# A third of the retention's value tiles scaled and written by VectorE instead of ScalarE

## The edit

Tiles 2, 5, 8 and 11 (all in bank 7) are taken out of ScalarE's program and put into VectorE's, each at a fixed place among the steps of the softmax. The arithmetic and the order of TensorE's work are the same; TensorE now waits for the freed banks of all three column blocks of a chunk before it reads its values.

```diff
                     if hh == 0:
-                        t.wait_ge(*empty(("vv", g, 2, c)))
+                        for vb in range(3):
+                            t.wait_ge(*empty(("vv", g, vb, c)))
...
+                def value(g, i):
+                    vb, c = i // NCH, i % NCH
+                    b = N.full(("vv", g, vb, c))[0]
+                    v.wait_ge(*full(("vv", g, vb, c)))
+                    for h, lo, hi in v_pieces(vb):
+                        ins = v.tensor_scalar(out=Vb[:, c, lo:hi], in0=bank(b)[:, lo - 512 * vb:hi - 512 * vb],
+                                              scalar1=zs[:, h:h + 1], scalar2=None, op0=ALU.mult)
+                    ins.then_inc(s_free[b], 1)
...  VectorE's order in layer0
                     maximum(0, g, 0)
+                    value(g, 2)
                     maximum(0, g, 1)
                     normalise(0, g, 0)
                     prob_in(0, g, 0)
+                    value(g, 5)
                     maximum(0, g, 2)
                     normalise(0, g, 1)
                     prob_in(0, g, 1)
                     maximum(0, g, 3)
                     normalise(0, g, 2)
+                    value(g, 8)
                     prob_in(0, g, 2)
                     normalise(0, g, 3)
+                    value(g, 11)
                     prob_in(0, g, 3)
...  ScalarE's order in layer0
                     exps(0, g, 0)
-                    value(g, 2)
                     value(g, 3)
                     exps(0, g, 1)
                     value(g, 4)
-                    value(g, 5)
                     value(g, 6)
                     exps(0, g, 2)
                     value(g, 7)
-                    value(g, 8)
                     exps(0, g, 3)
                     value(g, 9)
                     value(g, 10)
-                    value(g, 11)
```

## What the kernel has to compute

```python
h = rmsnorm(x, norm_pre_g[0])                       # x: (16, 2048, 1024)
q, k, v, xq, gate = split(h @ ret_w_in)             # widths 1024, 1024, 1536, 512, 2048
# retention, per chunk of 128 tokens and head (8 heads, 128 wide in q and k, 192 in v)
scores = (qn @ kn.T) * intra
out = scores @ vn + (qn @ state) * xi
state = state * chunk_decay + (kn * zeta).T @ vn
# memory attention, 4 heads, 256 rows of memory
p = softmax(xq @ mem_k.T * 128 ** -0.5)
xa = p @ mem_v
y = concat([groupnorm(out), xa]) * silu(gate)
x = x + rmsnorm(y @ ret_w_out, norm_post_g[0])
```

## Where the time went without the edit

| what | us |
|---|---|
| median of 3 runs (lowest, highest) | 2631.62 (2627.72, 2634.05) |
| profiled execution, its own time | 2632.59 |
| span of the profiled core | 2631.0 |
| TensorE matmuls busy in the span | 2298.6 (87%) |
| VectorE busy | 1247.9 (47%) |
| ScalarE busy | 1182.8 (45%) |
| granted TensorE clock of the cores | 0.959 to 0.967 of full |

### Profiler output for the unedited kernel

How to read it: one execution, slowest core, us unless ns; L and a number is a source line. 1 busy time by engine, 2 the same in 40 slices (tenths; PEclk the granted TensorE clock), 3 DMA queues, 4 the chain that set the end, 5 groups by cost and what they waited for, 6 DMA issues and landing times.

```text
span 2631.0 us, 46463 instructions; the slowest of 8 cores (2595.9 to 2631.0 us)
## 1 busy us (share of the span) xinstructions
PE 2298.6 (87%) x14656; PEld 1102.3 (42%) x14656; DVE 1247.9 (47%) x2939; ACT 1182.8 (45%) x2417; POOL 340.2 (13%) x337
## 2 busy tenths in 40 slices
PE   2667658699899999999999899899899989899998
PEld 1224225344444544444444444544444444544443
DVE  2425236334427666534426556542525756642625
ACT  2036017245362735546362453636355452635444
POOL 2701141000003022100002113100000313100000
PEclk9779779899999999999999999999999999999999
DMA  9999599685775334376675333447584533437583
GB/s 168 172 149 159 124 156 173 131 195 175 185 187 188 105 108 134 105 171 198 183 188 189 112 129 112 145 106 195 167 201 148 177 129 103 155 92 181 171 195 112
DMA packets 258698, 405.96 MB, mean 154 GB/s; under 512 B 35424, under 2 KB 139888, under 8 KB 256288
## 3 DMA queue, kind: packets, MB, share of 16 engines
q1 hardware_dynamic: 217584, 368.10, 49.5%
q0 software_dynamic: 40880, 34.88, 10.7%
HBM read 407.41 MB, written 64.75 MB: 179 GB/s over the span
## 4 chain that ended last, share of the span: by engine, by line
PE 61%; DVE 8%; another core or an unknown queue 6%; issue 6%; DMA 6%; ACT 5%; SPq 3%; POOL 3%; DVEq 0%; ACTq 0%; POOLq 0%
PE psum L395 32%; PE psum L568 9%; PE psum L588 7%; PE psum L621 6%; PE psum L404 2%; SPq L1490 2%; DMA win_s<-ret_w_in 2%; DMA arena<-wout_s 2%; DMA arena<-glu_s 2%; DVE small L903 1%; POOL small L1392 1%; DVE state L924 1%; PE psum L630 1%; PE psum L492 1%
## 5 line engine op out<-in xcount | busy, mean ns | idle before, releaser
L395 PE MATMUL psum<-hT,WS 128*128 128x512 bf16 x4096 | 937.3, 382 | 14.0 <-DMA WS<-win_s 8.0
L395 PEld LDWEIGHTS psum<-hT,WS 128*128 128x128 bf16 x4096 | 397.5, 98 | 474.6 <-issue 36.3
L395 PE MATMUL psum<-WS,hT 128*128 128x512 bf16 x1792 | 420.3, 391 | 80.7 <-DMA WS<-win_s 55.6
L1392 POOL TENSOR_TENSOR small<-small,mhalf 128x4 f32<-128x4 f32 (+1 forms) x148 | 117.9, 798 | 2167.8 <-DVE small L797 1533.7
L395 PEld LDWEIGHTS psum<-WS,hT 128*128 128x128 bf16 x1792 | 176.2, 100 | 299.8 <-issue 114.9
L568 PE MATMUL psum<-arena,yT 128*128 128x512 bf16 x1024 | 244.9, 400 | 47.9 <-DMA arena<-wout_s 45.4
L588 PE MATMUL psum<-arena,yT 128*128 128x512 bf16 x1024 | 226.2, 382 | 12.1 <-ACT yT L1208 12.1
L975 DVE SCALAR_TENSOR_TENSOR glu<-arena,psum 128x512 bf16<-128x512 f32 x96 | 65.8, 686 | 304.8 <-ACT arena L1298 304.8
L1124 ACT ACTIVATE junk<-psum 128x1024 bf16<-128x1024 f32 x64 | 65.4, 1021 | 314.2 <-PE psum L568 200.6
L621 PE MATMUL psum<-arena,WD 128*32 128x512 bf16 x3072 | 187.2, 386 | 12.0 <-DMA arena<-glu_s 12.0
L1182 ACT ACTIVATE xqT<-psum 128x512 bf16<-128x512 f32 x64 | 38.2, 597 | 312.4 <-PE psum L395 312.4
(11 more groups left out here) (103 smaller groups left out, 2588.3 us busy)
## 6 DMA issues: line engine op xcount, KB each, us to landing
WS<-win_s SPq DMA_DIRECT2D x736, 256.0 KB, 5.9
arena<-glu_s SPq DMA_DIRECT2D x384, 135.0 KB, 4.3
arena<-wout_s SPq DMA_DIRECT2D x48, 512.0 KB, 7.5
X<-x SPq DMA_DIRECT2D x32, 512.0 KB, 9.4
out<-X SPq DMA_DIRECT2D x32, 512.0 KB, 3.2
arena<-wout_s SPq DMA_DIRECT2D x16, 896.0 KB, 6.6
win_s<-ret_w_in POOLq DMA_DIRECT2D x12, 1024.0 KB, 83.2
glu_s<-glu SPq DMA_DIRECT2D x72, 128.5 KB, 4.0
```

The lines of the kernel that those rows point to most:

```text
L395: ins = t.matmul(out, lhsT=lhs(k), rhs=rhs(k), start=(k == 0), stop=(k == 7))
L1392: p.tensor_tensor(out=x, in0=x, in1=mhalf[:, 0:n], op=ALU.pow).then_inc(s_rstd, 1)
```

## Timing with the edit

Slower: a run takes 0.63% more time than it did.

The changed kernel takes 2647.3 us (median of 9 runs) beside 2636.17 us of the kernel before on the same chip; the ratio is 1.0063, 95% interval 1.0048 to 1.0078, or 13 to 21 us of 2636.

What follows compares the result with a forecast made beforehand. The prediction took TensorE to wait for VectorE, not ScalarE, in the softmax. Delays of 0.7 and 0.4 us, 1.1 us a stage, made 9 us in 8 stages, 8 us after absorption: 2639.5 us, between 2633 and 2646 us.

Steps and rivals of the forecast that it cites:

- the softmax is bound by VectorE: Softmax of a stage: TensorE waits for VectorE, not ScalarE; transposes lose 13.8 us to the normalising, about 1.7 us a stage.
- ScalarE's relief gains nothing: Value matmuls: no bank that ScalarE still has to empty holds one up, so taking tiles from it removes nothing.
- tiles 2 and 8 are free: VectorE's order: one fits before exponentials it awaits anyway, the other into idle time ahead of the third copy; no cost.
- Tile 5, forecast at 0.7 us a stage: Ahead of chunk 2's maximum: VectorE busy until about 871.05, so maximum, normalising and chunk 1's transposes come about 0.7 us later.
- Tile 11, forecast at 0.4 us: Ahead of VectorE's last copy: occupies VectorE until 884.45, where that copy started at 884.03; memory output moves by 0.4 us.
- the first stages absorb about 1 us of the 9: First stages, which wait for weights: they swallow part of the 9 us of delays, leaving 8 us.
- The step that failed: After the memory output: the retention's steps run in a chain, so both delays simply stay, 1.1 us a stage.

## Review

### Why the direction was right and the size too small

The main cause: value tile 5 was put ahead of the maximum of chunk 2 in VectorE's order, on the chain that TensorE waits for. TensorE's wait ahead of the transposes of chunk 1 grew from 1.14 to 1.96 us in a stage, and behind the longer wait its granted clock fell in some stages. With this tile alone on VectorE the kernel's ratio to before was 1.0048, and with this tile alone moved behind the normalising of chunk 1, all four tiles staying on VectorE, it was 1.0018, where the unchanged kernel measured against itself gave 1.0011. So most of the loss of the whole change, 1.0063 and 1.0054 in two measurements, is the order, not the work: of the 13.3 us by which the seven later softmaxes of a core grew (a softmax: from a stage's first score matmul to its memory output), 3.5 were left with tile 5 moved, and 0.1 with tile 11 given back to ScalarE as well.

- **That the softmax is bound by VectorE and that ScalarE's relief gains nothing: right.** ScalarE waited 2.38 us ahead of its next tile instead of 0.49 us. A tile costs VectorE as much as ScalarE: the four pieces of one took 1.13 us on the one and 1.14 us on the other.
- **That tiles 2 and 8 are free: right.** With tiles 2, 5 (behind the normalising) and 8 on VectorE the softmax took 24.13 us, as before the change.
- **Tile 5, forecast at 0.7 us a stage: 0.82 us.** The tile was priced at 0.9 to 1.0 us and counted from the end of its last matmul. VectorE began 0.11 us after that end (868.24 to 868.35) and kept the maximum waiting for another 1.04 us.
- **Tile 11, forecast at 0.4 us: 0.46 us.** With tile 5 out of the way and tile 11 in place the softmax was 24.59 us; with tile 11 back on ScalarE 24.13 us. This is read from traces; the times, 1.0018 and 1.0016, do not show it.
- **That the first stages absorb about 1 us of the 9: not borne out.** The second stage grew by 1.28 us like nearly all the others (the fourth grew by 1.64); only in the first does the scatter of the cores hide it. So the waits alone cost a core 9 us in seven stages, and 10 if the first pays too, where the forecast had 8.
- **The step that failed is a term that was missing.** The forecast valued a longer wait at its own length, 0.7 and 0.4 us a stage, and put what follows behind it at nothing. But behind the longer wait TensorE's granted clock fell in 19 of 56 stages of the 8 cores (18 in a second profile, none in the kernel before): in one of them it was 0.52 over 3 us, and eight matmuls took 3.30 us instead of 1.89. Each such stage is about 1.7 us longer, so a core loses 19 times 1.7 over 8, some 4 us, on top of the 9. Together that is 13, and the seven later softmaxes of a core were 13.3 and 13.0 us longer in two profiles. When five needless matmuls filled part of the longer wait, with every delay of VectorE left in place, the clock fell in none of 56 stages, and those softmaxes were 8.5 us longer than before.

The Trainium skill, "TensorE: Matmul & The Clock Gate", section "What's actually happening", says that the clock gate has two levels and that the lower is where the engine is put when it has been idle; this trace agrees, with 1.00 before the wait and 0.52 behind it. How long an idle stretch it takes stays open: 1.96 us was followed by a fall in some stages and not in others.

What the times cannot show: the kernel with the filled wait measured 1.0046 (1.0024 to 1.0068), which tells it neither from the change nor from the 9 to 10 us of the waits alone. That the falls of the clock end up in the time of the slowest core is read from the traces and not shown by a timed difference.

### What to carry to other kernels

Before work is moved to a less busy engine, look at its order around the place: a piece that stands ahead of an instruction which the bottleneck engine waits for costs its length less the slack that was there (0.82 us for a tile that held the next step back until 1.15 us after its matmuls ended, where 0.33 us had been free), and the same piece behind the steps that are waited for can cost nothing (the softmax took 25.41 us in the change and 24.59 us with this tile moved, the rest being another tile's). Price a longer wait of TensorE with what the clock does behind it, not only by its own length, and count that over all cores and stages, as one stage may not show it. And measure the unchanged kernel against itself when ratios below 1.002 are to be read.

### What was not expected of the hardware

The granted clock fell behind single waits of 1.96 us between dense matmuls (2.31 us in the fourth stage), in about a third of the stages (19 and 18 of 56), and in none behind the same wait at 1.14 us. Which stages fall differs from core to core and between profiles, although the instructions are the same. But they are not spread evenly: in both profiles of the change all the counted falls lie in the second, third, fourth and seventh of the eight stages, and none in the fifth, sixth and eighth, where the wait is 1.96 us as well. So the length of this wait alone does not decide; what does stays open.
